# A new order of the steps on all engines, and of six loads, in a fused hybrid decoder layer

## The chip, the cores and the metric

One Trainium2 chip, all 8 of its cores. The time is the device time of the slowest core in microseconds. The kernel before takes 217.12 us, the median of three runs (216.76, 217.12 and 217.59).

## The reference

The input x is one sequence of 512 tokens by 1024 channels, float32. It is normalised (RMS) and multiplied by one wide matrix w_in, whose columns split into the inputs of three token mixers, of their gates and of the merge:

```python
h = rms_norm(x, norm_g[l])
z = h @ w_in[l]
aq, ak, av, ag, bq, bkv, bbg, bg, cu, cg, mg = jnp.split(z, split_at, axis=-1)
...
ya = (oa * jax.nn.silu(ag)) @ w_branch[l, 0]
...
yb = (ob * jax.nn.silu(bg)) @ w_branch[l, 1]
...
yc = (oc * jax.nn.silu(cg)) @ w_branch[l, 2]
g = jax.nn.sigmoid(mg.reshape(Bn, S, N_BRANCH, D))
merged = g[:, :, 0] * ya + g[:, :, 1] * yb + g[:, :, 2] * yc
x = x + merged @ w_out[l]
```

oa is differential attention (4 heads, two softmax maps each, their difference weighted by a learned number). ob is sparse attention in 8 heads over 2 groups: compressed blocks of keys, selected blocks and a window, summed with sigmoid gates. oc is a causal mean over the last 2, 4, 8 or 16 tokens minus the token itself, and a small matrix per group.

## The kernel before, in words

**Tiling.** Each core makes the output for 64 of the 512 tokens. Queries, gates and merge inputs are needed for these tokens alone ("own" work); keys and values of all 512 tokens are made on every core ("kv" work). The 1024 channels are 8 slices of 128 (k = 0 to 7). Where accuracy matters, a float32 operand is split into a high part rounded to fp32r (on ScalarE, ACT) and the low rest (on VectorE, DVE), and TensorE (PE) makes three products instead of one (helper `three`, lines 1121 to 1123). `hT_hi` and `hT_lo` are the halves of the transposed input, `kv_hi` and `kv_lo` those of a weight unit, four units deep.

**The stream.** The weights come as items of 1 MB, in the order of the list STREAM. SyncE (SP) issues one load for each, in that order, line 489. Each goes to one of seven slots of `ring` (two slots of `more` are used late). Load n takes the slot of load n - 7, so SP first waits until that item is used up: for own items until PE has consumed them, for kv items until DVE has made the low half of the item's last unit (line 483). The first two slots hold the head of the input until DVE's channel sums and the split of sw 7 are done (line 477). SP works in order: a load whose slot isn't free holds up all behind it. Names: bq, ag, aq, bg, cg, mg0 to mg2, cu, av are column groups of w_in (two or four items each), cmp, ak and sw those for keys and values, ph the compression weights, wb0 to wb2 and wo the output matrices.

**The order of the work.** A text, SCHEDULE, lists all steps once, and each engine runs the parts of the steps that concern it, in the order of the text, with semaphores between the engines. So a step's place in the text sets its place in the queue of every engine that has a part in it. The steps of a kind:

- x k, split c k, kv c k: ACT and DVE make the halves of the input slice and of the weight unit (lines 586, 596 on ACT; 781, 775 on DVE), PE adds the unit's products to banks 0 to 3. cmp k does the same for the compression keys.
- own name: PE multiplies with one loaded item, lines 1057 (16 matmuls, for bq, ag, aq, bg, cg), 1062 (ph), 1066 (cu), 1113 (mg), and so on. The groups take banks 4 and 5 in turn, so a group waits until the group before the last has been drained.
- ssq, ssum, ownh, osum, sums, rrow, rdiag: the sums of squares for the normalisation. ACT squares the inputs in place (line 602), DVE adds (lines 790 to 793), GpSimd (POOL) makes ho, the own tokens' input (line 523), and adds sqo up to sso; PE sums over partitions.
- kd, ks, kn, ktr, ktd: drain keys and values, sum of squares per head, GpSimd's power step (lines 515, 516), scale, transpose on PE (line 1134), and split the transpose into halves on ACT and DVE. qs, qn, qtr, qtd: the same for the own queries. ktr, qtr, pt, gtr and others share one bank, `tr_bank`: each waits until the transposes before it have been drained.
- sc u, mx u, ps u, pt u, ptd u: scores of map u on PE, mask and maximum on DVE with the exponential on ACT, scale on DVE, transpose, drain. u = 0 to 3 are the differential heads, 4 to 7 the selected and 8 to 11 the window maps. pv multiplies with the values, wx and wxd build the differential output from x itself.
- cmpd, xb, htr, phi2, kctr, csc, cps, cpt: the compressed branch. pool, cw: the third mixer. drain, gate: gates through Tanh. merge, mtr, final: the merge and the output.

What waits for what around the steps that move: the transposes of ktr sw 0 need kn sw 1 and a free tr_bank, that is DVE's part of qtd bq (`Q_lo`). sc 4 needs ktr sw 1 drained. sc 5 needs the masking of sc 4. The slot of the first item of ak comes free with split cmp 3 on DVE, that of the first item behind ak.0 in turn with split ak 3.

```python
elif NSLOT <= n < NSLOT + 2:
    sp.wait_ge(ssum_done, 2)
    sp.wait_ge(lo_done, unit("sw", 7) + 1)
elif n >= NSLOT:
    was = STREAM[behind[n]]
    c = chunk_of(was)
    if c in KV:
        sp.wait_ge(lo_done, unit(c, 4 * int(was.split(".")[1]) + 3) + 1)
    elif c in ("av", "wb1"):
...
    else:
        wait_own(sp, was)
sp.dma_start(slot_view(slots[n]), wst[n - 2]).then_inc(ring_in[slots[n]], 16)
```

Of the kernel before, what the change touches and what calls it, by code (L numbers as in the profile page):

```python
# [15 lines left out]
WINDOWS = (2, 4, 8, 16)  # L16


STREAM = """sw.0 sw.1 bq.0 bq.1 ag.0 ag.1 cmp.0 aq.0 bg.0 bg.1 aq.1 mg0.0 mg0.1 ak.0 cg.0 cg.1 mg0.2 ak.1 mg0.3 ph.0 ph.1 ph.2 ph.3 mg1.0
    mg1.1 mg1.2 mg1.3 cu.0 cu.1 mg2.0 mg2.1 mg2.2 mg2.3 wb2.0 av.0 av.1 wb2.1 wb1.0 wb0.0 wb1.1 wb0.1 wo.0 wo.1 wo.2 wo.3""".split()  # L20
ITEM = 2048
FIRST_MORE = "mg2.3"
# [1 line left out]


SCHEDULE = """
    x 0, split sw 0, x 1, split sw 1, x 2, split sw 2, x 3, split sw 3, kv sw 0, kv sw 1, kv sw 2, split sw 4, x 4, kv sw 3, split sw 5,
    kv sw 4, x 5, split sw 6, x 6, kv sw 5, own bq.0, split sw 7, x 7, ssq 0, bbg, ssum 0, ssum 1, ownh, osum, ssq 1, own bq.1, qs bq,
    kv sw 6, consts, sums, kv sw 7, kd sw 0, kd sw 1, qn bq, ks sw 0, ks sw 1, qtr bq, split cmp 0, own ag.0, rdiag, drain bbg, split cmp 1,
    kd sw 2, split cmp 2, own ag.1, kn sw 0, ks sw 2, kd sw 3, drain ag, ks sw 3, cmp 0, kn sw 1, own aq.0, own bg.0, kn sw 2, qtd bq,  # L30
    gate ag, kn sw 3, ktr sw 0, own bg.1, own aq.1, ktr sw 1, cmp 1, split cmp 3, ktd sw 0, qs aq, ktd sw 1, qn aq, cmp 2, gates, drain bg,
    rrow, sc 4, cmp 3, mx 4, sc 5, split ak 0, qtr aq, split ak 1, ps 4, qtd aq, mx 5, own mg0.0, cmpd 0, own mg0.1, own cg.0, split ak 2,
    pt 4, cmpd 1, own cg.1, ps 5, sc 6, mx 6, kv ak 0, xb 0, kv ak 1, ps 6, sc 7, pt 5, own mg0.2, gate bg, ptd 4, pt 6, ptd 5, split ak 3,
    own mg0.3, sc 8, mx 7, ptd 6, drain mg0, mx 8, split ak 4, kv ak 2, drain cg, gtr bg, ps 7, ps 8, xb 1, kv ak 3, sc 9, pt 7, ptd 7, mx 9,
    split ak 5, split ak 6, kv ak 4, sc 10, pt 8, ps 9, pv 0, own ph.0, mx 10, kv ak 5, sc 11, ptd 8, split ak 7, pt 9, drain pv0, mx 11,
    own ph.1, own ph.2, gate cg, ptd 9, ps 10, own ph.3, pt 10, ps 11, drain ph, kv ak 6, kv ak 7, ptd 10, pt 11, kd ak 0, ptd 11, ks ak 0,
    own mg1.0, kd ak 1, kn ak 0, htr, own mg1.1, ks ak 1, kn ak 1, phi2, late, kd ak 2, pv 1, ktr ak 0, kd ak 3, own mg1.2, kctr, ks ak 2, xn,
    own mg1.3, drain mg1, kn ak 2, ks ak 3, csc, cps, ktd ak 0, ktr ak 1, own cu.0, kn ak 3, ktr ak 2, ktd ak 1, ktd ak 2, own cu.1, ktr ak 3,
    drain pv1, drain cu, ktd ak 3, cpt, pool, pv 2, drain pool, sc 0, cw, sc 1, mx 0, drain pv2, sc 2, sc 3, mx 1, ps 0, gtr cg, ps 1,
    own mg2.0, mx 2, pt 0, ptd 0, pt 1, ptd 1, mx 3, ps 2, own mg2.1, ps 3, own mg2.2, own mg2.3, pt 2, drain cw, ptd 2, drain mg2, pt 3,  # L40
    ptd 3, own wb2.0, wx 0, wx 1, wx 2, wxd 0, wxd 1, wxd 2, wx 3, wx 4, wx 5, wxd 3, wxd 4, wx 6, wxd 5, wxd 6, wx 7, wxd 7, own av.0,
    own av.1, own wb2.1, oas, own wb1.0, oan, merge 2, otr, merge1 0, otd, own wb0.0, own wb1.1, merge0 0, mtr 0, merge1 1, own wb0.1,
    merge0 1, own wo.0, mtr 1, final 0, own wo.1, own wo.2, final 1, own wo.3
"""


# [3 lines left out]
def hybrid_trunk(nc, xh, swh, xs_a, xs_b, wst, misc_in, late_in, xr_in, xn_in, out):  # L50
# [79 lines left out]
    with ctx:  # L130
# [331 lines left out]
        def _(sp):  # L462
# [941 lines left out]
```

## Time and profile before

| | us |
|---|---|
| median of three timed runs | 217.12 |
| the profiled execution | 198.03 |
| its span, core 4, the slowest | 196.5 |
| spans of the other cores | 194.0 to 195.9 |
| PE busy | 185.7 |
| DVE busy | 90.6 |
| ACT busy | 70.7 |
| GpSimd busy | 34.5 |

The profiled execution was 1.5 us longer than its span and 19 us shorter than the median of the timed runs. Times in the trace count from the first instruction of the core. A busy time is the time in which at least one instruction of the engine runs. The loads of the kernel move 53.5 MB per core, on average 272 GB/s over the span.

### The profile page before, as it was taken

The page shows a single profiled execution, that of the slowest core. Times are in us where ns is not written, and L with a number is a line of the kernel's source. Part 1 is how long each engine was busy: PE and PEld are TensorE (multiplying, and loading weights), DVE is VectorE, ACT ScalarE, POOL GpSimd, SP SyncE. Part 2 cuts the span into 40 slices and gives each one's busy share as a digit, 9 for nine tenths or more (in the row PEclk, how much of TensorE's full clock was granted, in tenths as well). Part 3 has the DMA queues.
Part 4 walks back from the last instruction along what each step waited for, and adds up shares of the span by engine and source line. Part 5 has one row for each costly group of instructions (what it writes and reads, how often), then busy time and mean ns, then how long its engine had stood idle before and what let it go on. Part 6 is the DMA issues. An engine that isn't in the chain of part 4 may idle for free.

```text
span 196.5 us, 3578 instructions; the slowest of 8 cores (194.0 to 196.5 us)
## 1 busy us (share of the span) xinstructions
PE 185.7 (94%) x1130; PEld 126.6 (64%) x1130; DVE 90.6 (46%) x184; ACT 70.7 (36%) x148; POOL 34.5 (18%) x53
## 2 busy tenths in 40 slices
PE   7999869999899999999999999999999999996993
PEld 7888547866477557558776755354763688874651
DVE  0466762557863658854636014246468200004401
ACT  3457910197241552454332153533343112200000
POOL 5000572455130003300000034161000000010000
PEclk9999969999999999999999999999999999999999
DMA  5999999999869999059927999999999999919102
GB/s 133 257 332 328 340 335 345 332 345 354 304 178 275 324 329 370 33 177 257 334 92 240 314 310 314 321 352 340 340 350 334 350 355 347 352 38 360 43 5 53
DMA packets 8259, 53.51 MB, mean 272 GB/s; under 512 B 944, under 2 KB 1200, under 8 KB 2224
## 3 DMA queue, kind: packets, MB, share of 16 engines
q1 hardware_dynamic: 7504, 50.39, 77.7%
q10 hardware_dynamic: 736, 2.88, 4.3%
q8 instruction: 10, 0.16, 0.4%
q14 instruction: 9, 0.07, 0.1%
HBM read 53.01 MB, written 0.26 MB: 271 GB/s over the span
## 4 chain that ended last, share of the span: by engine, by line
PE 74%; DMA 10%; issue 3%; ACT 3%; DVE 3%; SPq 2%; POOL 2%; DVEq 0%; ACTq 0%; POOLq 0%
PE PS L1113 11%; DMA ring<-wst 10%; PE PS L1292 7%; PE PS L1121 6%; PE PS L1057 6%; PE PS L1123 6%; PE PS L1122 6%; PE PS L1134 4%; PE PS L1062 4%; PE PS L1066 3%; PE PS L1089 3%; PE PS L1262 2%; PE PS L1275 2%; PE PS L1076 2%; PE PS L1096 2%
## 5 line engine op out<-in xcount | busy, mean ns | idle before, releaser
L1057 PE MATMUL PS<-ring,ho 128*64 128x256 f32 x160 | 20.3, 406 | 2.6 <-DMA ring<-wst 2.6
L515 POOL TENSOR_SCALAR st<-st 128x4 f32<-128x4 f32 (+3 forms) x12 | 4.6, 380 | 96.8 <-DVE st L843 53.9
L1113 PE MATMUL PS<-ring,ho 128*64 128x512 f32 x88 | 20.9, 603 | 0.0
L1121 PE MATMUL PS<-kv_hi,hT_hi 128*128 128x512 f32 x48 | 19.5, 406 | 0.0
L1123 PE MATMUL PS<-kv_hi,hT_lo 128*128 128x512 f32 x48 | 19.0, 395 | 0.0
L1122 PE MATMUL PS<-kv_lo,hT_hi 128*128 128x512 f32 x48 | 19.0, 395 | 0.0
L707 ACT ACTIVATE Pr<-Pr,st 128x512 f32<-128x512 f32 x12 | 8.7, 723 | 26.3 <-DVE st L939 26.3
L1057 PEld LDWEIGHTS PS<-ring,ho 128*64 128x64 f32 x160 | 11.8, 146 | 9.7 <-issue 5.4
L516 POOL TENSOR_TENSOR st<-st,half_pow 128x4 f32<-128x4 f32 (+3 forms) x12 | 14.2, 1187 | 1.8
L1292 PE MATMUL PS<-WT,xn_sb 128*128 128x256 f32 x64 | 14.1, 381 | 0.0
L1292 PEld LDWEIGHTS PS<-WT,xn_sb 128*128 128x128 f32 x64 | 12.1, 190 | 2.4 <-issue 0.8
L937 DVE TENSOR_TENSOR Pr<-PS,mask 128x512 f32<-128x512 f32 x12 | 8.3, 690 | 10.1 <-PE PS L1128 3.8
L775 DVE TENSOR_TENSOR kv_lo<-ring,kv_hi 128x512 fp32r<-128x512 f32 x12 | 8.1, 690 | 9.5 <-ACT kv_hi L596 9.1
L1113 PEld LDWEIGHTS PS<-ring,ho 128*64 128x64 f32 x88 | 5.5, 136 | 8.7 <-issue 8.6
L1121 PEld LDWEIGHTS PS<-kv_hi,hT_hi 128*128 128x128 f32 x48 | 9.0, 188 | 2.7 <-issue 0.8
L1123 PEld LDWEIGHTS PS<-kv_hi,hT_lo 128*128 128x128 f32 x48 | 9.0, 188 | 2.2
L1122 PEld LDWEIGHTS PS<-kv_lo,hT_hi 128*128 128x128 f32 x48 | 9.0, 188 | 1.9
L781 DVE SCALAR_TENSOR_TENSOR hT_lo<-head,hT_hi 128x512 fp32r<-128x512 f32 x8 | 6.0, 751 | 8.3 <-ACT hT_hi L586 8.3
L843 DVE TENSOR_REDUCE st<-sqk 128x4 f32<-128x256 f32 (+1 forms) x10 | 5.1, 523 | 10.1 <-ACT sqk L629 7.3
L954 DVE TENSOR_REDUCE st<-sqk 128x2 f32<-128x256 f32 x1 | 0.4, 420 | 19.7 <-ACT sqk L649 19.7
L939 DVE TENSOR_REDUCE st<-Pr 128x1 f32<-128x512 f32 x12 | 8.2, 686 | 1.3
L637 ACT ACTIVATE PHT<-PS,head 128x256 f32<-128x256 f32 x8 | 3.8, 473 | 13.8 <-PE PS L1292 13.8
(230 smaller groups left out, 330.8 us busy)
## 6 DMA issues: line engine op xcount, KB each, us to landing
ring<-wst SPq DMA_DIRECT2D x39, 1024.0 KB, 14.7
more<-wst SPq DMA_DIRECT2D x4, 1024.0 KB, 19.1
head<-xs_b SPq DMA_DIRECT2D x2, 1024.0 KB, 12.9
xn_sb<-xn ACTq DMA_DIRECT2D x2, 1024.0 KB, 14.9
head<-xs_a SPq DMA_DIRECT2D x3, 512.0 KB, 7.7
misc_sb<-misc SPq DMA_DIRECT2D x1, 928.0 KB, 16.2
late_sb<-late ACTq DMA_DIRECT2D x1, 384.0 KB, 9.6
head<-xh SPq DMA_DIRECT2D x1, 280.0 KB, 3.4
```

Source lines behind the costliest of these rows:

```text
L516: return pool.tensor_tensor(dst, dst, half_pow[0:dst.shape[0], :].broadcast_to(list(dst.shape)), ALU.pow)
L707: act.activation(Pr[:, n % 2, :], Pr[:, n % 2, :], ACT.Exp, bias=negmax[:, n % 2:n % 2 + 1], accum_out=rowsum[:, n % 2:n % 2 + 1]).then_in ...
L775: return dve.tensor_tensor(dst, src, hi.bitcast(F32), ALU.subtract)
L937: dve.tensor_tensor(Pr[:, n % 2, :], map_bank(a), mask[:, :], ALU.add).then_inc(masked, 1)
L939: dve.tensor_reduce(negmax[:, n % 2:n % 2 + 1], Pr[:, n % 2, :], AX.X, ALU.max, negate=True).then_inc(maxed, 1)
L1057: ins = pe.matmul(bank[rows_(m), 0:HB], ho[:, k, HALO:QH], w[:, o:o + HB], start=k == 0, stop=k == NK - 1)
L1062: ins = pe.matmul(bank[rows_(m), 0:HID], X[:, l, m, :], w[:, o:o + HID], start=l == 0, stop=l == LP - 1)
L1113: ins = pe.matmul(bank[rows_(n), :], ho[:, k, HALO:QH], w[:, o:o + BW], start=k == 0, stop=k == NK - 1)
L1121: pe.matmul(o, s[0], m[0], start=start, stop=False)
L1122: pe.matmul(o, s[0], m[1], start=False, stop=False)
L1123: return pe.matmul(o, s[1], m[0], start=False, stop=stop)
L1292: ins = pe.matmul(wx_bank(a), xn[:, t, a * P:(a + 1) * P], WT[:, t, :, :].rearrange("p h q -> p (h q)"), start=t == 0, stop=t == NT - 1)
```

## The change

It rewrites STREAM and SCHEDULE. The same 269 steps and the same 45 items stand in them. In the stream, ag.1 and cmp.0 change places, aq.0 and bg.0 too, and mg0.0, mg0.1, ak.0, cg.0, cg.1, mg0.2, ak.1, mg0.3 become cg.0, ak.0, mg0.0, mg0.1, cg.1, mg0.2, mg0.3, ak.1. The packed weights on the host follow the list. From own wb2.0 on, every engine's own order is as before; the order between engines is set by semaphores alone.

```diff
--- before.py
+++ after.py
@@ -16,7 +16,7 @@
 WINDOWS = (2, 4, 8, 16)
 
 
-STREAM = """sw.0 sw.1 bq.0 bq.1 ag.0 ag.1 cmp.0 aq.0 bg.0 bg.1 aq.1 mg0.0 mg0.1 ak.0 cg.0 cg.1 mg0.2 ak.1 mg0.3 ph.0 ph.1 ph.2 ph.3 mg1.0
+STREAM = """sw.0 sw.1 bq.0 bq.1 ag.0 cmp.0 ag.1 bg.0 aq.0 bg.1 aq.1 cg.0 ak.0 mg0.0 mg0.1 cg.1 mg0.2 mg0.3 ak.1 ph.0 ph.1 ph.2 ph.3 mg1.0
     mg1.1 mg1.2 mg1.3 cu.0 cu.1 mg2.0 mg2.1 mg2.2 mg2.3 wb2.0 av.0 av.1 wb2.1 wb1.0 wb0.0 wb1.1 wb0.1 wo.0 wo.1 wo.2 wo.3""".split()
 ITEM = 2048
 FIRST_MORE = "mg2.3"
@@ -24,23 +24,23 @@
 
 
 SCHEDULE = """
-    x 0, split sw 0, x 1, split sw 1, x 2, split sw 2, x 3, split sw 3, kv sw 0, kv sw 1, kv sw 2, split sw 4, x 4, kv sw 3, split sw 5,
-    kv sw 4, x 5, split sw 6, x 6, kv sw 5, own bq.0, split sw 7, x 7, ssq 0, bbg, ssum 0, ssum 1, ownh, osum, ssq 1, own bq.1, qs bq,
-    kv sw 6, consts, sums, kv sw 7, kd sw 0, kd sw 1, qn bq, ks sw 0, ks sw 1, qtr bq, split cmp 0, own ag.0, rdiag, drain bbg, split cmp 1,
-    kd sw 2, split cmp 2, own ag.1, kn sw 0, ks sw 2, kd sw 3, drain ag, ks sw 3, cmp 0, kn sw 1, own aq.0, own bg.0, kn sw 2, qtd bq,
-    gate ag, kn sw 3, ktr sw 0, own bg.1, own aq.1, ktr sw 1, cmp 1, split cmp 3, ktd sw 0, qs aq, ktd sw 1, qn aq, cmp 2, gates, drain bg,
-    rrow, sc 4, cmp 3, mx 4, sc 5, split ak 0, qtr aq, split ak 1, ps 4, qtd aq, mx 5, own mg0.0, cmpd 0, own mg0.1, own cg.0, split ak 2,
-    pt 4, cmpd 1, own cg.1, ps 5, sc 6, mx 6, kv ak 0, xb 0, kv ak 1, ps 6, sc 7, pt 5, own mg0.2, gate bg, ptd 4, pt 6, ptd 5, split ak 3,
-    own mg0.3, sc 8, mx 7, ptd 6, drain mg0, mx 8, split ak 4, kv ak 2, drain cg, gtr bg, ps 7, ps 8, xb 1, kv ak 3, sc 9, pt 7, ptd 7, mx 9,
-    split ak 5, split ak 6, kv ak 4, sc 10, pt 8, ps 9, pv 0, own ph.0, mx 10, kv ak 5, sc 11, ptd 8, split ak 7, pt 9, drain pv0, mx 11,
-    own ph.1, own ph.2, gate cg, ptd 9, ps 10, own ph.3, pt 10, ps 11, drain ph, kv ak 6, kv ak 7, ptd 10, pt 11, kd ak 0, ptd 11, ks ak 0,
-    own mg1.0, kd ak 1, kn ak 0, htr, own mg1.1, ks ak 1, kn ak 1, phi2, late, kd ak 2, pv 1, ktr ak 0, kd ak 3, own mg1.2, kctr, ks ak 2, xn,
-    own mg1.3, drain mg1, kn ak 2, ks ak 3, csc, cps, ktd ak 0, ktr ak 1, own cu.0, kn ak 3, ktr ak 2, ktd ak 1, ktd ak 2, own cu.1, ktr ak 3,
-    drain pv1, drain cu, ktd ak 3, cpt, pool, pv 2, drain pool, sc 0, cw, sc 1, mx 0, drain pv2, sc 2, sc 3, mx 1, ps 0, gtr cg, ps 1,
-    own mg2.0, mx 2, pt 0, ptd 0, pt 1, ptd 1, mx 3, ps 2, own mg2.1, ps 3, own mg2.2, own mg2.3, pt 2, drain cw, ptd 2, drain mg2, pt 3,
-    ptd 3, own wb2.0, wx 0, wx 1, wx 2, wxd 0, wxd 1, wxd 2, wx 3, wx 4, wx 5, wxd 3, wxd 4, wx 6, wxd 5, wxd 6, wx 7, wxd 7, own av.0,
-    own av.1, own wb2.1, oas, own wb1.0, oan, merge 2, otr, merge1 0, otd, own wb0.0, own wb1.1, merge0 0, mtr 0, merge1 1, own wb0.1,
-    merge0 1, own wo.0, mtr 1, final 0, own wo.1, own wo.2, final 1, own wo.3
+    x 0, split sw 0, x 1, split sw 1, x 2, split sw 2, x 3, split sw 3, kv sw 0, kv sw 1, ssq 0, kv sw 2, split sw 4, x 4, x 5, kv sw 3,
+    split sw 5, x 6, kv sw 4, x 7, kv sw 5, own bq.0, split sw 6, ownh, bbg, ssum 0, ssq 1, ssum 1, osum, own bq.1, split sw 7, qs bq, consts,
+    sums, kv sw 6, kv sw 7, qn bq, own ag.0, split cmp 0, rdiag, kd sw 0, ks sw 0, kn sw 0, qtr bq, kd sw 1, own ag.1, ks sw 1, drain bbg,
+    kd sw 2, ks sw 2, qtd bq, drain ag, kn sw 1, cmp 0, split cmp 1, kd sw 3, split cmp 2, own bg.0, ktr sw 0, own aq.0, ks sw 3, cmp 1,
+    ktd sw 0, kn sw 2, gates, split cmp 3, kn sw 3, rrow, own bg.1, gate ag, own aq.1, ktr sw 1, qs aq, ktd sw 1, cmp 2, sc 4, qn aq,
+    drain bg, cmp 3, split ak 0, sc 5, mx 4, qtr aq, own cg.0, mx 5, ps 4, split ak 1, own mg0.0, qtd aq, own mg0.1, pt 4, own cg.1,
+    split ak 2, cmpd 0, sc 6, kv ak 0, cmpd 1, ps 5, mx 6, sc 7, xb 0, kv ak 1, ps 6, split ak 3, pt 5, own mg0.2, ptd 4, pt 6, ptd 5, ptd 6,
+    mx 7, split ak 4, own mg0.3, sc 8, xb 1, kv ak 2, gate bg, drain cg, split ak 5, mx 8, ps 7, gtr bg, kv ak 3, split ak 6, sc 9, drain mg0,
+    gate cg, pt 7, own ph.0, ptd 7, mx 9, own ph.1, ps 8, pt 8, pv 0, sc 10, mx 10, ps 9, ptd 8, ps 10, kv ak 4, sc 11, own ph.2, pt 9,
+    split ak 7, ptd 9, own ph.3, mx 11, drain pv0, ps 11, pt 10, ptd 10, kv ak 5, kv ak 6, kv ak 7, drain ph, kd ak 0, ks ak 0, pt 11, ptd 11,
+    kd ak 1, own mg1.0, ks ak 1, htr, kn ak 0, kd ak 2, own mg1.1, phi2, pv 1, kd ak 3, own mg1.2, ks ak 2, kctr, ktr ak 0, own mg1.3,
+    kn ak 1, kn ak 2, late, xn, drain mg1, csc, drain pv1, ktd ak 0, ks ak 3, ktr ak 1, own cu.0, cps, kn ak 3, ktr ak 2, ktd ak 1, own cu.1,
+    ktd ak 2, ktr ak 3, drain cu, ktd ak 3, cpt, pool, pv 2, drain pv2, drain pool, sc 0, mx 0, sc 1, mx 1, sc 2, sc 3, ps 0, own mg2.0,
+    gtr cg, ps 1, pt 0, cw, pt 1, ptd 0, own mg2.1, mx 2, own mg2.2, mx 3, drain cw, ps 2, own mg2.3, ptd 1, ps 3, pt 2, pt 3, own wb2.0,
+    drain mg2, ptd 2, ptd 3, wx 0, wxd 0, wx 1, wxd 1, wx 2, wx 3, wxd 2, wx 4, wx 5, wxd 3, wx 6, wxd 4, wxd 5, wxd 6, wx 7, wxd 7, own av.0,
+    own av.1, oas, oan, own wb2.1, own wb1.0, otr, merge 2, otd, own wb0.0, merge1 0, merge0 0, own wb1.1, mtr 0, own wb0.1, merge1 1,
+    own wo.0, merge0 1, mtr 1, own wo.1, final 0, own wo.2, final 1, own wo.3
 """
 
 
```

## Rows read from the trace of the kernel before

Where it is not said otherwise, the core is core 4. A row of a timeline has start, duration, engine, line, operation, output and inputs, count, and in brackets the idle time before it with what ended it.

**Rows 1.** The page: busy time of each engine, and GB/s in 40 slices

```profile
PE 185.7 (94%) x1130; PEld 126.6 (64%) x1130; DVE 90.6 (46%) x184; ACT 70.7 (36%) x148; POOL 34.5 (18%) x53
GB/s 133 257 332 328 340 335 345 332 345 354 304 178 275 324 329 370 33 177 257 334 92 240 314 310 314 321 352 340 340 350 334 350 355 347 352 38 360 43 5 53
```

**Rows 2.** Waits of PE on core 4: total, times, longest, us

```profile
PE PS L1057 <- DMA ring<-wst: 2.6, 1, 2.6
PE PS L1134 <- DVE Q_lo L775: 1.0, 1, 1.0
```

**Rows 3.** Timelines of DVE and ACT, core 4 (start us, us, instruction, [idle before])

```profile
12.42 0.75 DVE L781 SCALAR_TENSOR_TENSOR hT_lo<-head,hT_hi 128x512 fp32r<-128x512 f32 x1
14.88 0.64 ACT L596 ACTIVATE kv_hi<-head 128x512 fp32r<-128x512 f32 x1 [2.05 <-DMA head<-xs_b]
20.80 1.90 ACT L602 ACTIVATE head<-head 128x2048 f32<-128x2048 f32 x1
```

**Rows 4.** Timelines of PE on cores 4 and 3, and a 4 us window of core 4

```profile
26.23 3.47 PE L1057 MATMUL PS<-ring,ho 128*64 128x256 f32 x16 [2.59 <-DMA ring<-wst]
...
24.95 1.95 PE L1057 MATMUL PS<-ring,ho 128*64 128x256 f32 x16 [0.83 <-DMA ring<-wst]
...
core 4: us, PE busy (x) PEld busy (x) DVE busy (x) ACT busy (x) POOL busy (x), PEclk, DMA share, GB/s
26.00:30.00 4.00, 3.77 (x34) 2.61 (x35) 2.23 (x3) 0.00 (x0) 2.61 (x3) 0.58 1.00 336
```

**Rows 5.** SyncE's first five loads of the weight stream, core 4

```profile
L489 SPq DMA_DIRECT2D ring<-wst x5: 538/654/739, 5.6 to 8.4; - x5
DMA to landing us min/median/max: 20.4/24.1/29.2
```

**Rows 6.** Timelines of GpSimd and DVE, core 4

```profile
21.20 1.81 POOL L523 TENSOR_TENSOR ho<-misc_sb,head 128x640 f32<-128x640 f32 x1 [15.95 <-DMA misc_sb<-misc]
...
24.19 1.17 DVE L791 TENSOR_TENSOR head<-head 128x512 f32<-128x512 f32 x1
...
26.95 0.69 DVE L791 TENSOR_TENSOR head<-head 128x512 f32<-128x512 f32 x1
```

**Rows 7.** Timelines of PE and of DVE's key drain, core 4

```profile
46.33 3.67 PE L1057 MATMUL PS<-ring,ho 128*64 128x256 f32 x32
50.97 0.63 PE L1134 MATMUL PS<-ident,kn 128*128 128x128 f32 x4 [0.97 <-DVE Q_lo L775]
...
57.22 1.39 DVE L775 TENSOR_TENSOR KB<-PS,KB 64x512 fp32r<-64x512 f32 x2 [0.88 <-ACT KB L659]
...
61.63 0.79 PE L1127 MATMUL PS<-KB,Q_hi 128*128 128x512 f32 x1
66.02 3.65 PE L1113 MATMUL PS<-ring,ho 128*64 128x512 f32 x16
```

**Rows 8.** Timelines of ACT and DVE around the first query drain, core 4

```profile
45.90 1.54 ACT L671 ACTIVATE Q_hi<-PS 64x256 fp32r<-64x256 f32 x4
...
49.11 1.72 DVE L775 TENSOR_TENSOR Q_lo<-PS,Q_hi 64x256 fp32r<-64x256 f32 x4
```

**Rows 9.** SyncE's issues of mg0.0 and mg0.1, core 4

```profile
L489 SPq DMA_DIRECT2D ring<-wst x2: 327/328/328, 41.8 to 43.5; - x2
```

**Rows 10.** SyncE's issues after two stops of the queue, core 4

```profile
L489 SPq DMA_DIRECT2D ring<-wst x4: 328/384/1910, 53.7 to 55.1; - x4
DMA to landing us min/median/max: 6.9/11.9/16.0
...
L489 SPq DMA_DIRECT2D ring<-wst x4: 328/384/1778, 83.5 to 84.9; - x4
DMA to landing us min/median/max: 6.5/11.9/15.7
```

**Rows 11.** Span and mean granted clock of two cores

```profile
core 3: 194.3 us, clock 1.000
core 4: 196.5 us, clock 0.991
```

## The prediction, made before the changed kernel was run

> **What bounds the kernel now.** I read the page first: TensorE (PE) is busy for 185.7 of 196.5 us [rows 1]. A new order of the same instructions can only remove idle time, so I listed what PE waited for on the slowest core, core 4 [rows 2]: 2.6 us for the first weight load, 1.0 us for DVE's Q_lo, and half a dozen others of 1.0 us or less. The reader should see how small the sum is, and that only one wait is for a load. The GB/s row has two deep dips (slices 17 and 21 of 40, that is from 78.6 and 98.3 us: 33 and 92), yet no PE wait stands there: those loads were early.
>
> The profiled execution took 198.03 us, 1.5 us more than its span. The median of the three timed runs is 217.12 us, 9.6% above it, and nothing shown says where the 19 us lie. I take the difference of the sum unscaled and subtract it from the median.
>
> **The tail: nothing.** On each engine the order from the first wb2 piece on is the old one, so PE's small waits around the last transposes stay. ACT still drains U right before PE's pool step, so that short wait stays as well. Pool and the score maps keep their order; cw moves behind mg2.0 and pt 0, into time where its operands are ready. Cost 0; cover: the mg2 pieces of 1.9 us each.
>
> **The start: nothing on core 4.** The square ssq 0, 1.90 us of ACT, moves ahead of split sw 4 [rows 3]. ACT was idle for 2.05 us there, until the load landed at 14.9; the square can begin when DVE has finished hT_lo 3 at 13.2 (same rows), so split sw 4 slips by about 0.3 us. What hides that is PE's 2.59 us wait for bq.0 [rows 4]: it starts at 23.6, ends with the load at 26.2, and load order ahead of bq.0 is unchanged. The sums on DVE come earlier, split sw 7 later (behind osum, whose PE part comes after bbg, at about 31). The next two loads wait for that split, so they issue at about 32.5. The last of the five loads ahead of them, issued at 8.4, landed 29.2 us later, at 37.6 [rows 5], so the queue keeps 5 us of work: 0.
>
> GpSimd's ho multiply took 1.81 us from 21.20, with little on DVE beside it; one and the same DVE addition took 1.17 us in the first sum and 0.69 in the second, both beside GpSimd's adding [rows 6]. The change moves the large DVE additions to about 21.3, on top of ho. If ho were drawn out by the ratio of these two, 1.7, it would end at 24.3, still ahead of bq.0's first matmul at 26.23: 0, and nothing on core 3, where it was at 24.95 [rows 4]. The Trainium skill (GPSIMD Engine Reference, Key points) says that GpSimd shares its SBUF interfaces with VectorE and contends with DVE instructions that have two SBUF inputs; by that rule the ordering speaks against the change, and the sum would still be the same on core 4.
>
> **The one wait that goes: -0.97 us.** PE's transposes of kn (ktr sw 0) began at 50.97 after 0.97 us of idle [rows 7]. What ended late was DVE's Q_lo, 49.11 to 50.83, behind ACT's Q_hi (45.90 to 47.44), which stood behind the key drains and the ag gate [rows 8]. In the new order ACT does qtd bq before drain ag, at about 42.2, since PE makes qtr bq by 41.6 (behind ag.0 instead of ahead of it); DVE does its part right behind ks sw 2, from 43.8 to 45.5, then kn sw 1 to about 46.5. PE comes to ktr sw 0 after bg.0, at 48.2. So both of its conditions hold with 1.7 us to spare. Late next would be kn sw 1, through GpSimd's power steps.
>
> **Six loads.** cmp.0 goes ahead of ag.1, bg.0 ahead of aq.0: the earliest of these is wanted over 2 us after it lands: 0. Then cg.0 and ak.0 go ahead of mg0.0 and mg0.1. cg.0's slot comes free with ag.0 at 41.4 and it lands near 53. ak.0's slot waits for the fourth cmp split on DVE; it was issued at 53.7, and working DVE's new order through I get 53.7 again. But SP issues in order, so mg0.0, mg0.1 and cg.1 now stand behind that wait, where mg0.0 and mg0.1 had been issued at 41.8 and 43.5 [rows 9]. After 53.7 the old queue landed its first load after 6.9 us and the fourth at 71.1 (55.1 + 16.0); another restart with an empty queue, at 83.5, gave 6.5 us and the fourth at 100.6, 17.1 after [rows 10]. So in the new order mg0.0 lands at about 64.4, mg0.1 at 67.8, cg.1 between 70.8 and 71.1. PE, early by 0.97, wants them at 66.9, 68.8 and 71.1 (old mg0.0 at 66.02 plus cg.0's 1.87, minus 0.97; then two pieces of 1.87 and a transpose) [rows 7]. Margins: 2.5, 1.0 and 0 to 0.3 us. I take 0; the lower bound is 0, since loads cannot make PE faster than its data, the upper 0.5 on this trace.
>
> Behind ak.0 stands more than loads: split ak 0 is now ahead of mx 4 on ACT and DVE. It waits for ak.0, landed by about 60.6; ACT comes to it at 60.1, DVE at 61.6. Queued behind it are mx 4 and, through the bank of scores, PE's sc 5 at 64.0, which needs DVE's mask addition at about 63.0: 1 us to spare, 0.
>
> A second narrow place is sc 4: it needs DVE's drain of ktr sw 1, 1.39 us of DVE, which now ends at about 60.55; PE arrives at 60.66, the old 61.63 minus 0.97 [rows 7]. I take +0.05, between 0 and 0.3.
>
> Later, ak's fourth split moves ahead of the bg gate and mx 7, so the queue restarts at about 79.5 and not 83.5; ph.0 is behind that wait now and lands at 86, wanted at 91.7; ph.1 at 90, wanted at 93.5: 0. pv 0, sc 10 and kv ak 4 change places with ph.0 and ph.1. kd, phi2 and kctr exchange places where ACT and DVE had slack: 0 each, bounds -0.3 and +0.5 together.
>
> **Sum.** -0.97 + 0.05 = -0.9 us: 197.1 for the profiled execution, 216.2 for the median. About 0.5%, 1.1 us, is what a measurement of this kernel can tell from no change, so this is the "same" class by a small margin.
>
> **Rivals.**
> - Loads limit the timed executions. The 19 us would then be late loads, and the idle stretches of the queue would count. The change restarts it 4 us earlier (79.5 against 83.5) and has one more load through before the next stop near 102. Gain: 0.9 plus up to half of those 4 us, 1.4 to 3: about 214.5. For: two dips in the DMA row [rows 1]. Against: PE waits for one load in 196 us [rows 2]. Chance with smaller gains of this sign (ACT's square for GpSimd's sso chain comes 1 us earlier, which helps cores whose bq.0 landed early): 0.36.
> - Slower: cg.1 and mg0.1 arrive late behind ak.0's wait. If in timed executions the fourth load after the restart takes 20% longer than 17.1 us, it lands at 74.2, 3.1 us late. A PE idle of 2.59 us was followed by a granted clock of 0.58, the lower level (1.2 GHz) for most of that stretch, where core 3 with 0.83 us of idle had a mean clock of 1.000 [rows 11], and bq.0 took 3.47 us instead of 1.95 [rows 4]. That adds 1.5: 3.1 + 1.5 - 0.9 = +3.7, with part made up by loads later on: 219.3. It decides from a fourth landing at 74.2 on; at 73.2 it is level. Against: seven cores have the same or more margin, the faster ones about 1 us more. Chance 0.20.
> - Nothing comes of it (217.1): the wait goes only if PE is fast. If PE ran 9.6% slower in timed executions, the 10.5 us of PE work from 39.5 to 50.0 would take 1.0 us more, and the 0.97 us would have been hidden already. Against: granted clocks of 0.991 and 1.000 on cores 4 and 3 [rows 11]. The Trainium skill (TensorE: Matmul & The Clock Gate, Part 1, Seeing it yourself) says that a peak-current limiter takes a die to a lower clock once a third core runs dense matmuls; the trace, eight busy cores at nearly full clock, does not agree, but the timed runs have no clock here. Chance 0.12.
>
> **Numbers.** Forecast (216.2, -0.9) 0.32, with its own range 215.6 to 216.9; nothing 0.12; more gain 0.36; slower 0.20. So faster 0.36, same 0.44, slower 0.20. The range of 8 in 10 goes from 213.7, most of the larger gain, to 218.7, half of the slower case.
>
> **What would show it.** Right: no PE wait for Q_lo before the first kn transposes; sc 4 without more than 0.2 us of idle; no wait for ring between 60 and 75 us; the second restart near 79.5 to 80; ph.0's matmuls near 91.7; span near 195.6. Wrong: a PE wait for the ring before mg0.1 or cg.1, followed by matmuls at half rate; PE idle before osum because ho or sso grew; or the trace 0.9 us shorter and the timed median not.

## The result and the profile after

| | before | after |
|---|---|---|
| median of seven runs each | 216.76 | 217.66 |
| lowest and highest | 198.42, 218.22 | 217.33, 217.99 |
| the profiled execution | 198.03 | 217.64 |
| slowest core: span, mean clock | 196.5, 0.991 | 216.1, 0.858 |
| spans of the cores at 0.997 or more | 194.0 to 195.1 | 194.5 to 195.3 |

The ratio stated for the two kernels is 1.0997, with a 95% interval of 1.0899 to 1.1094: slower. It can't be understood without one thing: it sets before's fastest executions, near 200 us and so without a pair of cores at a low clock, against executions of after that all had such a pair. Like with like, before's other five (those above 216 us) have a median of 217.12 and after's seven one of 217.66: +0.5 us, 0.25%, less than the half per cent that a measurement can tell here. The median of all seven moved by 0.4%.

The first view of the changed kernel is the span and mean granted clock of each core.

```profile
core 0: 194.8 us, clock 1.000
core 1: 194.5 us, clock 0.999
core 2: 215.7 us, clock 0.857
core 3: 216.1 us, clock 0.858
core 4: 194.9 us, clock 1.000
...
core 6: 197.8 us, clock 0.980
```

Cores 2 and 3 alone make the time. Eight cores run the same program, and the others end 20 us earlier, at the spans of before [rows 11]. So the order did not make the 20 us, and what it did has to be read on single cores. Two stretches serve for that in the rest of the text: from osum's first matmul to the first of sc 4, and from there to the first of av.0. The view of windows gives the length in us, the busy time and count of PE, its weight loads, DVE, ACT and GpSimd, the granted clock, DMA share and GB/s. Core 3 of before and then core 4 of after, both at full clock:

```profile
28.56:59.65 31.09, 30.12 (x196) 21.51 (x197) 18.74 (x53) 12.99 (x32) 11.65 (x16) 1.00 1.00 344
59.65:168.57 108.92, 108.14 (x584) 69.65 (x582) 49.83 (x96) 40.20 (x90) 12.23 (x13) 1.00 0.87 296
```

```profile
28.40:60.09 31.69, 31.31 (x199) 21.22 (x197) 18.84 (x53) 14.32 (x34) 10.23 (x16) 1.00 0.91 312
60.09:169.06 108.97, 108.19 (x582) 69.35 (x582) 50.72 (x98) 39.27 (x88) 12.44 (x13) 1.00 0.91 304
```

The counts of PE differ by three at most (some records are missing). The first stretch should have become 0.9 us shorter and is 0.6 longer. Its idle time did fall, from 0.97 to 0.38, and PE's busy time rose by 1.19, with the same matmuls. The second stretch looks level (+0.05), and the 22.55 us behind it are level. What gives the 0.6 back is the start: on cores at full clock osum began at 28.18 to 29.26 before and begins at 28.13 to 28.90 now, 0.4 earlier in the mean of one execution each. The spans end up the same.

The first matmul of sc 4 is a treacherous mark. Before, rrow (L1166) stands directly ahead of it, and part of rrow's time shows only behind the mark. PE on core 3 of before, then core 4 of after:

```profile
59.20 1.02 PE L1166 MATMUL PS<-Pr,ones 128*128 128x512 f32 x2
59.65 0.80 PE L1127 MATMUL PS<-KB,Q_hi 128*128 128x512 f32 x1
60.29 0.40 PE L1128 MATMUL PS<-KB,Q_lo 128*128 128x512 f32 x1
```

```profile
60.09 0.47 PE L1127 MATMUL PS<-KB,Q_hi 128*128 128x512 f32 x1 [0.39 <-DVE KB L775]
60.40 0.40 PE L1128 MATMUL PS<-KB,Q_lo 128*128 128x512 f32 x1
```

From the first to the second matmul of sc 4 it is 0.64 us before and 0.31 after. Counted to the second one, the first stretch is 31.73 before and 32.00 after, and the second 108.28 and 108.66. So the order costs 0.27 in the first part, though 0.59 of idle time went, and 0.38 in the second, where no wait is new. Over both, PE's idle time fell from 1.75 to 1.16 and its busy time rose from 138.26 to 139.50: +0.65 in all. The views below cut at the first matmul; where rrow's place differs between two kernels, 0.3 us belong on the other side of the cut.

PE's waits on core 4 (total, times, longest):

```profile
PE PS L1057 <- DMA ring<-wst: 1.8, 1, 1.8
...
PE PS L1089 <- ACT oA L739: 0.9, 1, 0.9
...
PE PS L1127 <- DVE KB L775: 0.4, 1, 0.4
```

The one for Q_lo [rows 2] is gone, one for DVE's key drain is new. PE's timeline of core 4, without the three-product groups; to be held beside [rows 7]:

```profile
39.31 0.44 PE L1134 MATMUL PS<-ident,zqb 128*128 128x128 f32 x2
39.68 1.95 PE L1057 MATMUL PS<-ring,ho 128*64 128x256 f32 x16
...
44.52 1.95 PE L1057 MATMUL PS<-ring,ho 128*64 128x256 f32 x16
46.40 0.66 PE L1134 MATMUL PS<-ident,kn 128*128 128x128 f32 x4
46.98 1.95 PE L1057 MATMUL PS<-ring,ho 128*64 128x256 f32 x16
...
51.73 1.02 PE L1166 MATMUL PS<-Pr,ones 128*128 128x512 f32 x2
52.68 3.67 PE L1057 MATMUL PS<-ring,ho 128*64 128x256 f32 x32
```

The reader should compare starts, not durations, since ends are modelled. The kn transposes at 46.40 start without idle. But a piece of 16 alone takes 1.88 us from its start to the next group's, where a pair of 32 takes 3.60, not 3.76. And rrow takes 0.95 from 51.73 to 52.68, where it took 0.45 before. With sc 4's first matmul that is 1.26 now against 1.09 before, so only 0.17 of this is lost.

SyncE's four issues on core 4 from the wait of ak.0's load on (ak.0, mg0.0, mg0.1, cg.1), with the time to their landing, and ph.0's behind the next stop:

```profile
L489 SPq DMA_DIRECT2D ring<-wst x4: 327/384/605, 52.1 to 53.5; - x4
...
DMA to landing us min/median/max: 4.8/9.6/13.8
...
L489 SPq DMA_DIRECT2D ring<-wst x1: 327/327/327, 79.8 to 79.8; - x1
...
DMA to landing us min/median/max: 4.7/4.7/4.7
```

### The profile page after: what moved, and what is told of

Same layout as the page of the kernel before. It is cut to its first block, busy times and chain, and to the rows that moved or that the text cites. A ratio compares the mean times of both kernels' runs of the same rounds, so it can differ in the third digit from the quotient of the medians.

```text
span 216.1 us, 3578 instructions; the slowest of 8 cores (194.5 to 216.1 us)
## 1 busy us (share of the span) xinstructions
PE 209.2 (97%) x1130; PEld 139.2 (64%) x1130; DVE 91.3 (42%) x184; ACT 71.5 (33%) x148; POOL 32.7 (15%) x53
## 4 chain that ended last, share of the span: by engine, by line
PE 82%; DMA 7%; POOL 3%; issue 2%; SPq 2%; DVE 1%; ACT 1%; DVEq 0%; POOLq 0%; ACTq 0%
PE PS L1113 12%; PE PS L1057 9%; PE PS L1121 8%; DMA misc_sb<-misc 7%; PE PS L1123 7%; PE PS L1122 7%; PE PS L1292 6%; PE PS L1134 4%; PE PS L1062 4%; PE PS L1066 4%; PE PS L1089 3%; PE PS L1275 2%; PE PS L1262 2%; PE PS L1076 2%; PE PS L1127 2%
## 5 line engine op out<-in xcount | busy, mean ns | idle before, releaser
L1113 PE MATMUL PS<-ring,ho 128*64 128x512 f32 x88 | 25.1, 707 | 0.0
L1057 PE MATMUL PS<-ring,ho 128*64 128x256 f32 x160 | 23.1, 442 | 0.0
L1121 PE MATMUL PS<-kv_hi,hT_hi 128*128 128x512 f32 x48 | 21.1, 439 | 0.0
L1122 PE MATMUL PS<-kv_lo,hT_hi 128*128 128x512 f32 x48 | 20.8, 433 | 0.0
L1123 PE MATMUL PS<-kv_hi,hT_lo 128*128 128x512 f32 x48 | 20.8, 433 | 0.0
L1123 PEld LDWEIGHTS PS<-kv_hi,hT_lo 128*128 128x128 f32 x48 | 10.5, 218 | 2.1
L1121 PEld LDWEIGHTS PS<-kv_hi,hT_hi 128*128 128x128 f32 x48 | 10.5, 218 | 2.0
L1122 PEld LDWEIGHTS PS<-kv_lo,hT_hi 128*128 128x128 f32 x48 | 10.5, 218 | 2.0
L720 ACT ACTIVATE PT<-PS 128x512 f32<-128x512 f32 x8 | 4.8, 596 | 13.4 <-PE PS L1134 13.3
L1062 PE MATMUL PS<-ring,X 128*64 128x256 f32 x64 | 9.1, 441 | 0.0
```

Of the source, the lines that this page charges most:

```text
L1057: ins = pe.matmul(bank[rows_(m), 0:HB], ho[:, k, HALO:QH], w[:, o:o + HB], start=k == 0, stop=k == NK - 1)
L1062: ins = pe.matmul(bank[rows_(m), 0:HID], X[:, l, m, :], w[:, o:o + HID], start=l == 0, stop=l == LP - 1)
L1113: ins = pe.matmul(bank[rows_(n), :], ho[:, k, HALO:QH], w[:, o:o + BW], start=k == 0, stop=k == NK - 1)
L1121: pe.matmul(o, s[0], m[0], start=start, stop=False)
L1122: pe.matmul(o, s[0], m[1], start=False, stop=False)
L1123: return pe.matmul(o, s[1], m[0], start=False, stop=stop)
```

## The experiments

Fifteen kernels ran. Each paragraph gives the edit, what was put on record, and the result; stretches are those of cores at full clock.

**b_again and a_again** are before and after, unchanged, beside before on one chip.

> The kernel before, unchanged, to see each core of each of its executions. Theory A (the orders are alike and the granted clock sets the time): executions with a pair of cores at a mean granted clock near 0.86 take 216 to 218 us, executions without one 197 to 201 us; cores at clock 1.00 have spans of 194.0 to 195.5 us. From the first osum matmul to PE's last one it takes 162.6 us on such cores. Rival (the old order by itself keeps the clock up): most executions have no core below 0.97 and take about 198 us.

> The changed kernel again, on the same chip as the kernel before. Theory A: it has executions of both kinds like the kernel before; those with a slow pair of cores within 0.5% of the same kind of the kernel before (217 to 218 us), cores at clock 1.00 with spans of 194.2 to 195.5 us and 163.2 us from the first osum matmul to PE's last. Rival B (the new order brings the lower clock): every execution has at least one pair of cores near 0.86 and takes 217 to 218 us while the kernel before has executions near 198 us.

b_again took 220.12 us in the median (199.77 to 221.88, seven runs), a_again 202.06 (199.1 to 225.63, six), before there 219.89 (198.39 to 221.98, eleven). One kernel differs from itself by 20 us, and here the "slower" kernel has the lower median. Both rivals fail: five of seven executions of b_again had a pair near 0.86, so the old order does not keep the clock up, and one of six of a_again had one, so the new order does not bring it down. The forecast for executions with such a pair (216 to 218 us) was too low for this chip: they took 220 to 222, and 225.63 in a_again. The stretches repeat on the cores at full clock: 31.07 to 31.12 and 108.92 for before's order, 31.65 to 31.69 and mostly 108.98 for after's. There are exceptions (109.32 on core 6 of b_third), but over several cores the stretches can tell 0.1 us, the medians nothing under some per cent.

**qtd_early**: before, with the query drain alone moved, as the change moves it.

```diff
-ks sw 2, kd sw 3
+ks sw 2, qtd bq, kd sw 3
...
-kn sw 2, qtd bq, gate ag
+kn sw 2, gate ag
```

> The kernel before with one step moved: the drain of the query transpose (qtd bq) right behind ks sw 2. PE's order and the loads are the old ones. Theory A: the 0.97 us wait before the first kn transposes goes and nothing replaces it, so 161.6 us instead of 162.6 from the first osum matmul to PE's last on cores at clock 1.00, and spans 1.0 us shorter there; in cores with the lower clock nothing to 0.5 us. Rival C (what PE gains there is lost at the next wait whatever the order): 162.3 to 162.6 us and a new wait before sc 4.

Windows of core 3:

```profile
28.53:58.56 30.03, 30.03 (x196) 21.53 (x197) 18.66 (x53) 13.00 (x32) 11.12 (x16) 1.00 1.00 351
58.56:167.48 108.92, 108.14 (x584) 69.67 (x582) 49.87 (x96) 40.21 (x90) 12.24 (x13) 1.00 0.87 297
```

1.06 us less in the first stretch, no idle left in it, nothing lost in the second, and spans of 193.2 to 194.1. The term of 0.97 was right, and it can be had alone at full clock. The timed median says nothing of it: 201.06 (197.08 to 223.8, eight), beside 219.89 for before, as only three of eight executions had a pair at 0.86 or below. A repeat, **qtd_again**, had been given this:

> The kernel before with qtd bq behind ks sw 2, once more and beside before on the same chip. Theory N: cores at full clock have spans 1.0 us below those of before (193.0 to 194.1 against 194.0 to 195.1), cores of a pair at about 0.86 have the same spans as before, within 0.3 us. Rival: both are 1 us shorter.

Its two cores at full clock gave 30.03 and 30.36; over its three executions (198.8, 203.54, 203.91) such cores had spans of 193.9 to 194.8, part of them above the range on record. No core was near 0.86, so its second half stays untested by it.

**first_new and rest_new** split the change at the query transposes: first_new has after's steps up to qtr aq and after's loads up to aq.1 and then before's order, rest_new the reverse.

> The new order up to qtr aq on all engines and for the loads up to aq.1, then the steps left over in the old order. Theory D (a change of kind in PE's order, own pieces, key products and transposes in turn, costs about 0.1 us each): on cores at clock 1.00 the way from the first osum matmul to PE's last takes 163.1 to 163.3 us, as in the changed kernel (163.2), though the 0.97 us wait is gone: the loss lies in this first part. Rival E (the loss comes from the later part, from ph.0 on): 162.0 to 162.4 us.

> The old order up to qtr aq and for the loads up to aq.1, then the steps left over in the new order, with the new order of the later loads. Theory D (the loss lies in the first part): the way from the first osum matmul to the first av matmul takes 139.9 to 140.2 us on cores at clock 1.00, as before (140.0). Rival E (the later part costs as well): 140.3 us or more, or a PE wait for the ring before cg.1.

first_new shows after's 31.65 to 31.69 in the first stretch, rest_new before's 31.09. But rest_new's second stretch is 109.34, 0.42 longer, with no PE wait that before lacks there. From osum to av it takes 140.43 and 140.46 us on the two cores at full clock: theory D's range is missed, and the rival, that the later part costs as well, holds. With the mark at the second matmul of sc 4 the two halves fit the whole: 108.71 in rest_new, 108.66 in after, 108.28 in before. The later loss stands between own mg0.3 and own mg1.0 (32.41 us from start to start on core 3 of before, 33.00 on core 3 of rest_new), where ph pieces and key products change places and ph stands in three places instead of two; 0.17 comes back behind it.

first_new's second stretch is 108.78 on core 2, but 111.50 on core 3 and 112.85 on core 6, whose clock also fell to half for 3.4 us, behind a wait of 2.3. Core 3 of first_new, from DVE's timeline and then PE's:

```profile
65.73 0.69 DVE L775 TENSOR_TENSOR kv_lo<-ring,kv_hi 128x512 fp32r<-128x512 f32 x1 [3.55 <-ACT kv_hi L596]
66.34 0.68 DVE L937 TENSOR_TENSOR Pr<-PS,mask 128x512 f32<-128x512 f32 x1
```

```profile
67.49 0.47 PE L1127 MATMUL PS<-KB,Q_hi 128*128 128x512 f32 x1 [2.57 <-DVE Pr L937]
```

split ak 0 stands ahead of mx 4 in the new order, and with the old loads ak.0 still comes behind mg0.0 and mg0.1. ACT waits for that item, DVE for ACT, the mask addition stands behind both, and PE waits 2.57 us for sc 5's bank. So these steps need the new order of the loads too. Executions: 219.58 in the median for first_new (200.82 to 220.53, eight; before there 219.89), 220.66 for rest_new (220.38 to 222.7, six; before there 220.57, 200.45 to 222.04, eleven).

**a_ktd_first**: after, with the second key drain ahead of the query sums, to take away the KB wait.

```diff
-ktr sw 1, qs aq, ktd sw 1, cmp 2
+ktr sw 1, ktd sw 1, qs aq, cmp 2
```

> The changed kernel with one step moved: ktd sw 1 ahead of qs aq, so that ACT and DVE drain the second key transpose before the query sums. Theory A: the new 0.39 us wait before sc 4 falls to about 0.1 and the way from the first osum matmul to the first av matmul from 140.65 to 140.35 us on cores at clock 1.00. Rival: qn aq comes later by as much and PE waits before qtr aq instead: 140.6.

A miss. The KB wait stayed (first stretch 31.66), since ACT waited there for PE's transposes and DVE for ACT, not for a place in their queues. And the later sums made the query scale (qn aq) late, for which DVE waited 1.8 us on GpSimd, and with it mx 4: PE waited 1.5 us for Pr at sc 5, and the second stretch took 110.67. Osum to av came to 142.33 on core 1. Executions: 220.57 in the median (202.02 to 220.8, four).

**ph_in_turn**: qtd_early, with three compression pieces and two groups of key products in turn.

```diff
-own ph.1, own ph.2, gate cg
+own ph.1, kv ak 6, own ph.2, kv ak 7, gate cg
...
-drain ph, kv ak 6, kv ak 7, ptd 10
+drain ph, ptd 10
```

> The kernel with the query drain moved (qtd_early) and two key products moved between the ph pieces: ph.1, kv ak 6, ph.2, kv ak 7, ph.3 in place of ph.1, ph.2, ph.3, kv ak 6, kv ak 7. PE changes kind four times more, the work is the same. Theory D (each change costs some 0.1 us): 139.2 to 139.4 us from the first osum matmul to the first av matmul against 138.95, with no wait shown in the waits. Rival F (changes are free; the loss of the changed kernel was in waits the profile splits up): 138.9 to 139.0.

```profile
29.92:59.96 30.04, 30.04 (x197) 21.53 (x197) 18.63 (x53) 12.97 (x32) 11.12 (x16) 1.00 1.00 329
59.96:170.67 110.71, 109.05 (x585) 69.38 (x583) 49.83 (x96) 39.95 (x90) 12.60 (x13) 1.00 0.89 291
```

These are the windows of core 0. The second stretch is 1.79 us longer than qtd_early's, and osum to av took 140.75, far above both ranges on record. Of this 0.9 is a wait for PT, which does not bear on the question: pt 11 had come right behind pt 10. PE's busy time rose by 0.91, of which the three ph pieces (from start to next start) account for 0.29 (5.34 to 5.63) and the two kv groups for 0.31 (5.68 to 5.99). So 0.60 us that no wait of PE shows. Four changes between ph and kv came in, about 0.15 each; two, between kv and the transposes around them, went, and if those had cost as much the price is twice that. The kernel's executions took 199.89 to 206.6 us (205.75 in the median, six), where ten of before's eleven there took 220 or more: no core was near 0.86, though five of the six had cores near 0.95.

**a_paired**: after, with like pieces put back beside each other in the first part.

```diff
-qtr bq, kd sw 1, own ag.1
+own ag.1, qtr bq, kd sw 1
...
-own bg.0, ktr sw 0, own aq.0
+own bg.0, own aq.0, ktr sw 0
...
-kn sw 3, rrow, own bg.1
+kn sw 3, own bg.1
...
-cmp 2, sc 4
+cmp 2, rrow, sc 4
```

> The changed kernel with three PE pieces put next to their like: own ag.1 ahead of qtr bq and so behind ag.0, own aq.0 right behind own bg.0, rrow next to sc 4. Theory A (a change from one kind of matmul to another costs PE about 0.1 to 0.15 us that no wait shows, and rrow among the products costs 0.49 us): from osum to sc 4 a core at full clock takes 31.66 - 0.49 (rrow back at 0.46) - 0.3 to 0.4 (four changes fewer, and at least part of the KB wait behind rrow) = 30.7 to 30.9 us; rrow's own time is 0.46 again and the pair of own pieces 3.60 to 3.67. Rival (the time is DVE's: sc 4 ends with the key drain, whatever PE does between): the KB wait grows by what PE saves and osum to sc 4 stays at 31.5 to 31.7.

Windows of core 4, at full clock, then of core 3, at the lower one:

```profile
28.31:58.72 30.41, 30.24 (x197) 21.23 (x197) 18.96 (x54) 12.50 (x30) 10.07 (x16) 1.00 0.88 288
58.72:169.27 110.55, 108.80 (x584) 69.55 (x582) 50.63 (x97) 41.25 (x92) 12.48 (x13) 1.00 0.95 309
...
28.60:63.79 35.19, 35.19 (x199) 24.52 (x197) 19.09 (x54) 12.49 (x30) 10.03 (x16) 0.81 0.80 259
```

PE's busy time in the first stretch falls from 31.31 to 30.24, close to before's 30.12, and the idle time falls too, from 0.38 to 0.17. Of the 1.07 us of busy time 0.33 has only gone behind the mark, as rrow stands ahead of sc 4 again; counted to sc 4's second matmul the stretch is 31.04, 0.96 shorter than after's. The rival, that DVE sets the end of the stretch, is wrong. The theory's 30.7 to 30.9 was still too high: 30.41. But all of it is given back: the second stretch takes 110.55, osum to av 140.96 against after's 140.66. With rrow late, ACT's reading of it (L608) came at 59.13 on core 0, where after had it at 52.75, and the gates and split ak 0 stood behind it; mx 4 was late, and PE waited 1.0 us for Pr at sc 5. Spans of the cores at full clock 194.8 to 196.2, times 217.82 to 218.14 in three runs.

**zero_weights**: before, with zeros in the place of all weights that the stream brings from bq.0 on; the order, the bytes and the instructions are before's.

```diff
-wst = np.ascontiguousarray(wst)
+wst = np.zeros(wst.shape, np.float32)
```

> The kernel before, with zeros in place of the streamed weights (all but those of sw), so that most matmuls multiply by zero; instructions, loads and waits are the same. Theory G (the lower clock of a pair of cores comes with the current that the matmuls draw, whatever the order of the steps): no execution has a pair near 0.86, all take 197 to 204 us. Rival H (it comes with the activity alone, or with the chip's state): at least half of the executions have such a pair and take 216 to 222 us.

Six executions took 197.46 to 200.28, where ten of before's eleven on the same chip took 220.25 to 222.04. Windows of core 1:

```profile
29.30:60.38 31.08, 30.12 (x197) 21.51 (x197) 18.73 (x53) 12.97 (x32) 11.65 (x16) 1.00 1.01 332
60.38:169.29 108.91, 108.14 (x584) 69.69 (x583) 49.83 (x96) 40.19 (x90) 12.24 (x13) 1.00 0.91 291
```

The same stretches to 0.01 us with the same loads, and no core of the six executions had a mean clock below 0.98. So the 20 us are PE's clock, which depends on the data, and not late loads. One caution: executions come in series. ph_in_turn on the same chip, with the real weights, had no pair near 0.86 in six either; but it had cores near 0.95 in five of them, and zero_weights had none.

**start_and_qtd**: before, with after's steps up to osum and the early query drain, nothing else.

```diff
-kv sw 1, kv sw 2, split sw 4, x 4, kv sw 3, split sw 5
+kv sw 1, ssq 0, kv sw 2, split sw 4, x 4, x 5, kv sw 3, split sw 5
...
-split sw 7, x 7, ssq 0, bbg, ssum 0, ssum 1, ownh, osum, ssq 1
+split sw 6, ownh, bbg, ssum 0, ssq 1, ssum 1, osum, split sw 7
...
-ks sw 2, kd sw 3
+ks sw 2, qtd bq, kd sw 3
```

> The kernel before with two parts of the change alone: its steps up to osum (ssq 0 ahead of split sw 4, ownh ahead of bbg and the sums) and qtd bq behind ks sw 2. Theory: the two gains add. On cores at full clock osum begins 0.3 to 0.4 us earlier than the 28.8 of before (mean of those cores), osum to sc 4 is 30.04 and osum to the end 161.5, so spans are 192.9 to 193.7 against 194.0 to 195.1. Rival: what osum gains is lost again at own bq.1 or kv sw 6, which wait for the load or for the split of sw 7 that now stands behind osum: osum to sc 4 is then 30.3 to 30.5 and the spans are 193.3 to 194.1, those of the early query drain alone. In the timed executions both leave the lower clock of a pair of cores as often as in before, so their median says little: 197 to 200 in executions without it, 218 to 222 with it.

Windows of core 4 and of core 3:

```profile
27.99:58.05 30.06, 30.06 (x199) 21.52 (x197) 19.35 (x54) 12.97 (x32) 11.11 (x16) 1.00 1.00 341
58.05:166.97 108.92, 108.15 (x585) 69.69 (x583) 49.84 (x96) 40.16 (x90) 12.23 (x13) 1.00 0.90 298
...
29.00:64.21 35.21, 35.21 (x198) 24.88 (x197) 19.37 (x54) 12.99 (x32) 11.11 (x16) 0.81 1.00 330
64.21:189.01 124.80, 124.33 (x584) 78.43 (x582) 49.92 (x96) 40.35 (x90) 11.47 (x13) 0.84 0.79 250
```

The gains add on most cores: over eight executions, 37 cores at full clock have spans of 192.4 to 194.1, median 193.3, against 194.6 for the 53 cores of before at that clock on the same chip. In the trace two of six such cores show part of the recorded rival: 30.50 and 30.14 in the first stretch and spans of 194.1. On the first of them PE waited 0.23 us for the load of aq.1, as it had 0.53 on core 2 of ph_in_turn: with the wait for Q_lo gone, PE is there 1 us earlier. The timed median was 217.0 (216.63 to 217.91), all eight with a pair at 0.86; before on the same chip had nine such executions of eleven, with a median of 216.95 (216.73 to 218.22). The last guess on record for it, 218 to 222 in such executions, was too high for this chip. The better order at full clock gives nothing where a pair is at the lower one.

**b_third, b_slow_3, b_slow_4, b_slow_5** are before again, to catch a trace of it with such a pair.

> The kernel before once more, for a trace with a pair of cores at the lower clock. Theory N (at a granted clock of 0.81 PE comes to the transposes of kn so much later that Q_lo is there, so the wait that the early drain takes away was hidden in such executions): a core at 0.81 shows no PE wait for Q_lo, and from osum to sc 4 it takes 35.2 us, as the early drain did at that clock, while a core at full clock in the same execution takes 31.09 with the wait of 0.97. Rival (the wait is there at either clock): 36.0 to 36.4 us with a wait of 0.8 to 1.0. If no pair is at the lower clock in this profile, the run tells nothing of the two.

> The kernel before again, for a trace with a pair of cores at the lower clock, which the run before this did not give. Theory N (the wait for Q_lo is hidden at a granted clock of 0.81): no such wait on a core at 0.81 from before osum to sc 4, and 35.2 us between the two. Rival (the wait is there at either clock): 36.0 to 36.4 us. Without such a pair in the profile it tells nothing of the two.

> As the run ahead of it, a second chance for such a trace: theory N 35.2 us from osum to sc 4 on a core at 0.81 and no wait for Q_lo, the rival 36.0 to 36.4 us with the wait.

> As the two runs ahead of it, a third chance for such a trace: theory N 35.2 us from osum to sc 4 on a core at 0.81 and no wait for Q_lo, the rival 36.0 to 36.4 us with the wait.

b_third (199.65) and b_slow_4 (198.73) had no such pair. In b_slow_5 it fell to 0.81 only at 56 us, behind the disputed wait, which was there (1.0). b_slow_3 (222.11) decides. Its cores 6 and 7 were at 0.8125 from 35 us on; its core 1 stayed at full clock. DVE's Q_lo and PE's transposes of kn, core 6:

```profile
47.69 1.72 DVE L775 TENSOR_TENSOR Q_lo<-PS,Q_hi 64x256 fp32r<-64x256 f32 x4
...
50.82 0.75 PE L1134 MATMUL PS<-ident,kn 128*128 128x128 f32 x4
```

and core 1 of the same execution:

```profile
47.70 1.72 DVE L775 TENSOR_TENSOR Q_lo<-PS,Q_hi 64x256 fp32r<-64x256 f32 x4
...
49.57 0.63 PE L1134 MATMUL PS<-ident,kn 128*128 128x128 f32 x4 [0.96 <-DVE Q_lo L775]
```

DVE was done at 49.4 on both. PE at full clock came at 48.6 and waited; at 0.8125 it came at 50.82 and found Q_lo there. Core 6 took 34.18 us from osum to sc 4. That is not the 35.2 expected, since its clock fell only at 35; qtd_early's core 6, whose clock fell at 34.9, took 34.28. With the early drain and without it: the same, on one pair of cores each.

## Why the prediction was right or wrong

The forecast was 216.2, 0.9 less than before; the median came to 217.66, and like with like it is 0.5 more, which a measurement can't tell from nothing. That it lies inside the range of 213.7 to 218.7 is no merit of the sum, as the range was drawn wide for other reasons. Point by point:

- **The wait for Q_lo.** Right at full clock: 0.97 us went, and alone it gives 1.06.
- **The failed step** is the sentence that "a new order of the same instructions can only remove idle time", with the edits costed at 0 because work hid them. From osum to av PE's busy time grew by 1.24 us (138.26 to 139.50), 0.86 of it ahead of sc 4's second matmul and 0.38 behind, while 0.59 of idle time went. This term was missing from the sum, and it is larger than the gain. a_paired takes 0.74 of the first part back with three moved pieces, and ph_in_turn makes 0.6 elsewhere. A count of the changes of kind alone does not give these numbers: from osum to sc 4 there are 16 of them in after and 14 in before and in a_paired. What PE loses at which change, and why, was not isolated; the loss shows as closer or wider starts, never as a wait.
- **A second step failed in the timed runs**: "I take the difference of the sum unscaled and subtract it from the median". The wait of 0.97 was read at a granted clock of 0.991 to 1.000, and the timed runs had a pair of cores at 0.8125, where b_slow_3 shows it to be absent.
- **sc 4.** The place and the releaser were right, the size not: taken as 0.05 between 0 and 0.3, measured 0.39.
- **The start.** Taken as 0 in the sum, and named in a rival as a help for cores with an early bq.0. It was 0.4 us in the mean of one trace each, 0.2 between b_again and a_again on one chip (28.76 and 28.52), and start_and_qtd keeps it. GpSimd's ho multiply beside DVE's large addition took 2.03 us on core 4, not 1.81, and ended at 23.6, ahead of bq.0: no loss there, as forecast.
- **The loads.** The mechanism held: ak.0 went out at 52.1 (forecast 53.7), cg.1 landed at 67.3 and PE came to it at 70.1, a margin of 2.8 where 0 to 0.3 was forecast, as the queue's restart was also faster (4.8 us to the first landing, not 6.9 [rows 10]). The second restart came at 79.8, forecast 79.5; ph.0 landed at 84.5, forecast 86, and its matmuls ran from 90.8. "0 each" for what changes places around ph, sc 10 and kd did not hold: the 0.38 us of the later part lie there.
- **split ak 0 ahead of mx 4.** Rightly seen as a narrow place, 1 us to spare. It cost first_new up to 2.6 and a_paired 1.0 us. In a_ktd_first the 1.5 us at the same place came from qn aq, which stands ahead of it.
- **Rival "loads limit the timed runs"** (0.36). Wrong: zero_weights has the same loads and none of the 20 us.
- **Rival "late cg.1"** (0.20). Wrong in size: the traces of after and a_again have one such wait, 0.17 us on core 1 of a_again. By its own numbers it would be level at a landing of 72.0 (71.1 + 0.9), not at 73.2.
- **Rival "nothing comes of it"** (0.12). This was the one that set the timed runs, and b_slow_3 shows its mechanism as it was written. It was given too little, because the one trace at hand had cores at 0.991 and 1.000. It named 9.6% less speed; cores 2 and 3 of after have spans 11% longer than core 4's. The windows of core 3:

```profile
28.80:65.33 36.53, 36.53 (x196) 24.39 (x197) 18.95 (x53) 14.45 (x34) 10.04 (x16) 0.81 0.79 262
65.33:190.36 125.03, 124.55 (x583) 78.17 (x583) 50.05 (x98) 39.28 (x88) 11.69 (x13) 0.84 0.80 266
```

The granted clock is 0.81 of full here. Both waits are gone, Q_lo's and KB's, and what is left of the change is PE's own cost. No trace of before has the pair that early, but start_and_qtd has before's order on PE: from osum to av it took 160.01 on core 3, after 161.56, 1.55 us more (36.53 against 35.21 and 125.03 against 124.80, 0.4 us of the first difference being rrow's place at the mark). The start gave 0.4 back at full clock; what it gives at the lower one no run separates. Like with like, the timed runs moved by +0.5. The Trainium skill (TensorE: Matmul & The Clock Gate, Part 1, Seeing it yourself) says that such a limiter acts at 13/16 once three cores of a die are busy with dense matmuls, depends on the data, and is not tripped by zeros. The traces agree on 0.8125 and on the zeros. They differ on the extent: it is a pair of cores in most traces (2 and 3 in after, 6 and 7 in qtd_early), while the rest of the die stays at full clock. In ph_in_turn it was all four cores of a die, and in two executions of a_ktd_first all eight cores had a mean near 0.87.

## What to carry to other kernels

PE-bound work has a price for its order: try to keep matmul groups of one kind together, and check PE's busy time over a stretch between two fixed matmuls, not only its waits. Take as a mark a matmul with the same neighbour ahead of it in both kernels; here the wrong mark moved 0.33 us from one stretch to the other and made the second look free. Before a wait is costed as a gain, ask at which clock the timed runs are: at 0.81 of the clock a wait of 1 us for another engine was hidden, and its removal gave nothing. Where executions differ by 20 us for a reason that the order does not set, compare such stretches on several cores at one clock; they repeat to 0.1 us.

## What the hardware did that was not expected

- The pair at 0.8125. It began at 13.5 us in after, at 10.4 and 14.7 in start_and_qtd and a_paired, at 34.6 in qtd_early, at 35 and 57 in b_slow_3, at 55 and 183 in rest_new and at 183 in a_again, on different pairs, and at 151 in ph_in_turn on a whole die. Where it ended while PE still had work it had lasted 158 to 162 us. Cores with a mean clock of 0.85 to 0.87 have spans 19 to 26 us above 195, those of two executions with 0.82 27 to 29, and in ph_in_turn it added 7.
- Single cores at half clock (the 1.2 GHz level) for 3 to 14 us, mostly around bq.0 and osum, where PE has idle time: core 6 of after from 29.7 to 36.5 lost 3.1 us in the first stretch (34.82 against 31.69), core 5 of a_again from 26.8 to 40.5 lost 4.7, others with it behind osum mostly 1.6 to 2.0. On one chip about half of the cores outside the low pairs had a mean clock of 0.96 to 0.99, with before's order and with after's.
